# Merge gates computed inside differential attention, feed-forward tiles inside the output projection, and layer norms that centre first

**Profile.** How to read it: one execution, slowest core, us unless ns; L and a number is a source line. 1 busy time by engine, 2 the same in 40 slices (tenths; PEclk the granted TensorE clock), 3 DMA queues, 4 the chain that set the end, 5 groups by cost and what they waited for, 6 DMA issues and landing times.

```text
span 2882.3 us, 48862 instructions; the slowest of 8 cores (2874.1 to 2882.3 us)
## 1 busy us (share of the span) xinstructions
PE 2512.7 (87%) x16544; PEld 1281.2 (44%) x16544; DVE 1273.2 (44%) x2696; ACT 1166.7 (40%) x1482; POOL 775.4 (27%) x1457
## 2 busy tenths in 40 slices
PE   4967789887998799999978787897879987999997
PEld 2444454444443344444435454444544433444443
DVE  3754544355335512222675636334544473122227
ACT  2358791477223511011434697715752243100112
POOL 1144430222113600010641434202221164001008
PEclk9979899999999899999989798998989998999999
DMA  9420002500253343051564100024004434223212
GB/s 186 62 30 2 2 2 34 63 2 1 27 51 92 95 65 42 0 77 23 155 137 60 19 2 2 5 34 59 2 1 40 49 117 77 37 30 48 38 16 117
DMA packets 190496, 136.95 MB, mean 48 GB/s; under 512 B 106160, under 2 KB 175024, under 8 KB 189744
## 3 DMA queue, kind: packets, MB, share of 16 engines
q0 software_dynamic: 171760, 70.24, 21.2%
q1 hardware_dynamic: 18496, 63.59, 6.9%
HBM read 183.57 MB, written 16.78 MB: 70 GB/s over the span
## 4 chain that ended last, share of the span: by engine, by line
PE 69%; DVE 12%; ACT 8%; issue 5%; POOL 2%; DMA 2%; DVEq 1%; ACTq 0%; POOLq 0%; SPq 0%
PE ps L504 16%; PE ps L1455 11%; PE ps L1460 11%; PE ps L1475 11%; ACT PT L864 7%; PE ps L1109 4%; PE ps L799 3%; PE ps L1093 2%; PE ps L1029 2%; PE ps L1274 2%; PE ps L1268 2%; PE ps L1366 2%; DMA xf<-x 1%; DVE ac L1184 1%; PE ps L817 1%
## 5 line engine op out<-in xcount | busy, mean ns | idle before, releaser
L864 ACT ACTIVATE PT<-ps 128x1024 bf16<-128x1024 f32 (+1 forms) x496 | 437.9, 932 | 115.6 <-PE ps L799 112.7
L1490 ACT ACTIVATE sgt<-ps 128x512 bf16<-128x512 f32 x176 | 105.2, 598 | 648.6 <-PE ps L1455 648.6
L1511 DVE TENSOR_TENSOR AT<-ps,sgt 128x512 bf16<-128x512 f32 x176 | 121.8, 692 | 502.4 <-PE ps L1460 502.4
L1455 PE MATMUL ps<-h1T,wgub 128*128 128x512 bf16 x1408 | 336.0, 382 | 3.5 <-ACTq L497 3.5
L1460 PE MATMUL ps<-h1T,wgub 128*128 128x512 bf16 x1408 | 334.9, 381 | 0.0
L1475 PE MATMUL ps<-WDN,AT 128*128 128x512 bf16 x1408 | 306.8, 379 | 0.0
L1141 ACT ACTIVATE DT<-ps 128x1024 bf16<-128x1024 f32 (+1 forms) x288 | 261.0, 985 | 89.2 <-PE ps L1093 88.5
L504 PE MATMUL ps<-xT,mwbuf 128*128 128x512 bf16 x1024 | 236.2, 385 | 2.4 <-SPq L497 2.4
L1109 PE MATMUL ps<-VD,DT 128*128 128x129 bf16 x2176 | 193.4, 231 | 38.4 <-DVE ac L1184 21.7
L885 POOL TENSOR_SCALAR_AFFINE_SELECT PT<-PT 128x128 bf16<-128x128 bf16 x512 | 142.9, 305 | 297.3 <-ACT PT L864 293.8
L1455 PEld LDWEIGHTS ps<-h1T,wgub 128*128 128x128 bf16 x1408 | 138.3, 98 | 171.5 <-issue 7.3
(11 more groups left out here) (189 smaller groups left out, 3242.8 us busy)
## 6 DMA issues: line engine op xcount, KB each, us to landing
wgub<-wgu POOLq DMA_DIRECT2D x44, 512.0 KB, 5.5
xf<-x SPq DMA_DIRECT2D x32, 512.0 KB, 5.4
xt<-x SPq DMA_DIRECT2D x32, 512.0 KB, 3.5
out<-z2acc SPq DMA_DIRECT2D x32, 512.0 KB, 2.9
WDN<-wdn POOLq DMA_DIRECT2D x44, 256.0 KB, 12.7
mwbuf<-wgm POOLq DMA_DIRECT2D x32, 256.0 KB, 5.8
wbuf<-wn POOLq DMA_DIRECT2D x20, 256.0 KB, 8.4
dwbuf<-wd POOLq DMA_DIRECT2D x20, 256.0 KB, 5.3
```

The lines of the kernel that those rows point to most:

```text
L864: act.activation(out=PT[n % NPT][:, 0:st["width"]], in_=ps[:, b:b + 2, :].rearrange("p a b -> p (a b)")[:, 0:st["width"]], func=AF.Exp, sc ...
L1455: mm = pe.matmul(pb(b), lhsT=wgub[j % 3][:, k, 0:128], rhs=h1T[:, k, cs], start=k == 0, stop=k == 7)
L1490: act.activation(out=sgt[n % 2][:], in_=pb(2 * (n % 3)), func=AF.Silu).then_inc(*tick("sgt", (s, half, n)))
L1511: dve.tensor_tensor(out=AT[:, jj, tg * 512:(tg + 1) * 512], in0=pb(2 * (n % 3) + 1), in1=sgt[n % 2][:], op=ALU.mult).then_inc(*tick("AT", ...
```

**Timings so far.**

| what | value |
|---|---|
| profiled execution | 2883.75 us; span of its slowest core (core 1) 2882.3 us, cores 2874.1 to 2882.3 us |
| TensorE busy | 2512.7 us, 87% of the span |
| VectorE, ScalarE, GpSimd busy | 1273.2, 1166.7, 775.4 us |
| mean granted TensorE clock, core 1 | 0.946 of full speed |
| gate projections, one sequence | 512 matmuls, 117.9 us busy |
| output projection, one sequence | 256 matmuls, 58.8 us busy |
| GpSimd gain of the first norm, one sequence | 16 operations, 37.7 us busy |

**Computes.**

```python
gm = jax.nn.sigmoid(g_merge).reshape(B, S, 2, D)          # g_merge = x @ w_in[:, last 2048 columns]
merged = gm[:, :, 0] * (y_a @ w_branch_a) + gm[:, :, 1] * (y_b @ w_branch_b)
...
h = layer_norm(DEEPNORM_ALPHA * h + merged @ w_o, ln1_g[l], ln1_b[l])
h = layer_norm(DEEPNORM_ALPHA * h + swiglu(h, w_gate_up[l], w_down[l]), ln2_g[l], ln2_b[l])

def layer_norm(x, g, b):
    mu = x.mean(-1, keepdims=True)
    var = jnp.square(x - mu).mean(-1, keepdims=True)
    return (x - mu) * lax.rsqrt(var + LN_EPS) * g + b
```

**Modification.**

- Half of the gate tiles (channels 0 to 511 of both gates, 32 tiles) are computed during da, in PSUM bank 7, three matmuls to a step, as tanh of half the value; GpSimd then takes 0.5 t + 0.5. Merge computes the other half and pairs one ready tile with one full one.
- The drains and waits for all engines at the ends of da, mg and wo are gone; waits on single results stand in their place. The transpose of the last head follows merge's first pair.
- The residual rows are loaded straight into their place, eight ahead, during merge; wo uses two pairs of banks, and six feed-forward tiles are put between its row tiles, a seventh before its last transpose.
- Both norms: ScalarE computes (mean - x) from VectorE's statistics alone, GpSimd multiplies by the gain and computes the inverse root, and VectorE's last instruction applies b - z * root. One small GpSimd operation per tile is gone.

```diff
+FF_HEAD = [(0, 0), (1, 0), (0, 1), (1, 1), (0, 2), (1, 2), (2, 0), (2, 1), (2, 2), (0, 3), (1, 3), (2, 3)]
+
+FF_AFTER = [8, 9, 12, 13, 16, 17]
...
+EARLY = [(3, 0), (3, 1), (0, 0), (0, 1), (1, 0), (1, 1), (2, 0), (2, 1)]
...
+                slot = "turn", todo.pop(0)[0]
+            elif u < 32:
+                slot, u = ("gate", u), u + 1
+            if slot:
+                held, before = before, slot
+        st["slot"], st["held"], st["part"] = slot, held, n % 3
+    assert u == 32 and not todo
     return out
...
+        def gate(st):
+
+            u, part = st["slot"][1], st["part"]
+            t, tg = u // 4, u % 4
+            if part == 0:
+                if tg == 0:
+                    pe.wait_ge(*at(f"mwbuf{t % 4}", (s, t)))
+                seventh(st)
+            for k in range(3 * part, min(3 * part + 3, 8)):
+                mm = pe.matmul(pb(7), lhsT=mwbuf[t % 4][:, k, :], rhs=xT[:, k, tg * 512:(tg + 1) * 512], start=k == 0,
+                               stop=k == 7)
+            if part == 2:
+                mm.then_inc(*tick("gate", (s, u)))
+
+        def seventh(st):
+
+            if st["held"]:
+                kind, i = st["held"]
+                pe.wait_ge(*at("yb" if kind == "turn" else "gth", (s, i)))
...
         def turn(f):
             pe.wait_ge(*at("dy", (s, f)))
-            if f:
-                pe.wait_ge(*at("yb", (s, f - 1)))
             for qb in range(4):
                 mm = pe.transpose(out=pbf(7)[:, qb * 128:(qb + 1) * 128], in_=ydb[f % 2][:, qb, :], identity=ident[:])
             mm.then_inc(*tick("dyT", (s, f)))
 
         for n in range(len(steps) + 3):
+            kind = None
             if n < len(steps):
                 scores(n)
+                st = steps[n]
+                kind = st["slot"][0] if st["slot"] else None
+                if kind == "turn" and st["part"] == 0:
+                    seventh(st)
+                    turn(st["slot"][1])
+                if kind == "gate" and st["part"] == 2:
+                    gate(st)
             if n >= 3:
-                if steps[n - 3]["turn"] is not None:
-                    turn(steps[n - 3]["turn"])
                 values(n - 3)
-        turn(15)
...
-        end_stage(act, "act", s, "da")
+            if st["part"] == 2 and st["slot"] and st["slot"][0] == "gate":
+                u = st["slot"][1]
+                act.wait_ge(*at("gate", (s, u)))
+                if u >= 2:
+                    act.wait_ge(*at("gfix", (s, u - 2)))
+                act.activation(out=gth[u % 2][:], in_=pb(7), func=AF.Tanh, scale=0.5).then_inc(*tick("gth", (s, u)))
...
+        def gate(u):
+
+            t, tg = u // 4, u % 4
+            if t >= 2 and u % 8 == 0:
+                pool.wait_ge(*at("dqk", (s, 36 * (t // 2) - 1)))
+            pool.wait_ge(*at("gth", (s, u)))
+            pool.tensor_scalar(out=early(t)[:, tg * 512:(tg + 1) * 512], in0=gth[u % 2][:], scalar1=0.5, scalar2=0.5,
+                               op0=ALU.mult, op1=ALU.add).then_inc(*tick("gfix", (s, u)))
+            if tg == 3:
+                gate_weights(s, t + 4)
...
+    def pe_mg(s, turn):
+
+        pe.wait_ge(*at("wa", s))
+        pe.wait_ge(*at("wb", s))
+        for p in range(16):
+            i, tg = p // 4, p % 4
+            cs = slice(tg * 512, (tg + 1) * 512)
+            ready, full = 2 * p, 2 * p + 1
             for half in range(2):
-                pe.wait_ge(*at(f"mwbuf{(2 * m + half) % 4}", (s, "wab", m)))
-            for tg in range(NQ):
-                n = 4 * m + tg
-                cs = slice(tg * 512, (tg + 1) * 512)
-                b = 4 * (n % 2)
-                if n >= 2:
-                    pe.wait_ge(*at("sg0", (s, n - 2)))
-                proj(b, mwbuf[2 * m % 4], tg).then_inc(*tick("gm0", (s, n)))
-                if n >= 2:
-                    pe.wait_ge(*at("sg1", (s, n - 2)))
-                proj(b + 1, mwbuf[(2 * m + 1) % 4], tg).then_inc(*tick("gm1", (s, n)))
-                if n >= 2:
+                t = 8 + 2 * i + half
+                if tg == 0:
+                    pe.wait_ge(*at(f"mwbuf{t % 4}", (s, t)))
+                if p == 0:
+                    pe.wait_ge(*at("dexp", (s, 143)))
+                else:
+                    pe.wait_ge(*at(f"sg{half}", (s, full - 2)))
+                proj(half, mwbuf[t % 4], tg).then_inc(*tick(f"gm{half}", (s, full)))
+            for n, m, b in ((ready, i, 4), (full, i + 4, 2)):
+                if p:
                     pe.wait_ge(*at("mt0", (s, n - 2)))
+                elif n == ready:
+                    pe.wait_ge(*at("dfree", (s, 15, 2)))
                 for kc in range(4):
-                    mm = pe.matmul(pb(b + 2), lhsT=WA[:, kc, m * 128:(m + 1) * 128], rhs=YA[:, kc, cs], start=kc == 0,
+                    mm = pe.matmul(pb(b), lhsT=WA[:, kc, m * 128:(m + 1) * 128], rhs=YA[:, kc, cs], start=kc == 0,
                                    stop=kc == 3)
                 mm.then_inc(*tick("bra", (s, n)))
-                if n >= 2:
+                if p:
                     pe.wait_ge(*at("mt1", (s, n - 2)))
+                if i == 0:
+                    pe.wait_ge(*at("yb", (s, 12 + tg)))
                 for kc in range(4):
-                    mm = pe.matmul(pb(b + 3), lhsT=WB[:, kc, m * 128:(m + 1) * 128], rhs=YB[:, kc, cs], start=kc == 0,
+                    mm = pe.matmul(pb(b + 1), lhsT=WB[:, kc, m * 128:(m + 1) * 128], rhs=YB[:, kc, cs], start=kc == 0,
                                    stop=kc == 3)
                 mm.then_inc(*tick("brb", (s, n)))
-        end_stage(pe, "pe", s, "mg")
+            if p == 0:
+                pe.wait_ge(*at("gth", (s, 31)))
+                turn(15)
...
+    def z_load(s, tt):
+
+        if tt >= 8:
+            sp.wait_ge(*at("zt", (s, tt - 8)))
+        sp.dma_start(out=z(tt), in_=x_rows(s, tt)).then_inc(*land(f"xz{tt % 8}", (s, tt)))
 
     def sp_mg(s):
-        end_stage(sp, "sp", s, "mg")
+        sp.wait_ge(*at("yb", (s, 15)))
+        for tt in range(8):
+            z_load(s, tt)
...
+    def ln_centre(z_, mv_, key):
+
+        act.wait_ge(*at("lnstat", (*key, 1)))
+        act.activation(out=z_, in_=z_, func=AF.Identity, bias=mv_[:, 0:1], scale=-1.0).then_inc(*tick("lnx", key))
+
...
-        pool.wait_ge(*at("lnr", (*key, 0)))
-        pool.tensor_scalar(out=rstd_[:, 1:2], in0=mv_[:, 0:1], scalar1=-1.0, scalar2=rstd_[:, 0:1], op0=ALU.mult,
-                           op1=ALU.mult).then_inc(*tick("lnr", (*key, 1)))
-
-    def ln_level(z, rstd_, key):
-        act.wait_ge(*at("lnr", (*key, 1)))
-        act.activation(out=z, in_=z, func=AF.Identity, bias=rstd_[:, 1:2], scale=rstd_[:, 0:1]).then_inc(*tick("lnx", key))
-
-    def ln_gain(z, g_, key):
+
+    def ln_gain(z_, g_, key):
         pool.wait_ge(*at("lnx", key))
-        pool.tensor_tensor(out=z, in0=z, in1=g_[:], op=ALU.mult).then_inc(*tick("lng_p", key))
-
-    def ln_shift(z, b_, to, key):
+        pool.tensor_tensor(out=z_, in0=z_, in1=g_[:], op=ALU.mult).then_inc(*tick("lng_p", key))
+
+    def ln_shift(z_, rstd_, b_, key):
+
         dve.wait_ge(*at("lng_p", key))
-        dve.tensor_tensor(out=to, in0=z, in1=b_[:], op=ALU.add).then_inc(*tick("lnh", key))
+        dve.wait_ge(*at("lnr", (*key, 0)))
+        dve.scalar_tensor_tensor(out=z_, in0=z_, scalar=rstd_[:, 0:1], in1=b_[:], op0=ALU.mult, op1=ALU.subtract,
+                                 reverse1=True).then_inc(*tick("lnh", key))
...
-        for tt in range(NTT + 3):
+        for tt in range(NTT + 2):
             if tt < NTT:
-                b = 2 * (tt % 3)
-                if tt >= 3:
-                    pe.wait_ge(*at("zt", (s, tt - 3)))
+                b = 2 * (tt % 2)
+                if tt >= 2:
+                    pe.wait_ge(*at("zt", (s, tt - 2)))
+                else:
+                    pe.wait_ge(*at("mt1" if tt else "sg1", (s, 31)))
+                if tt % 4 == 0:
+                    pe.wait_ge(*at("mtd", (s, 25 + tt // 2)))
                 for hf in range(2):
                     if tt == 0:
                         pe.wait_ge(*at(f"wo{hf}", s))
...
                 mm.then_inc(*tick("wo", (s, tt)))
             if tt >= 3:
                 turn(tt - 3)
-        end_stage(pe, "pe", s, "wo")
+            if tt in FF_AFTER:
+                pe_ff_tile(s, 0, FF_AFTER.index(tt))
+        pe_ff_tile(s, 0, len(FF_AFTER))
+        turn(NTT - 1)
...
+    def pe_ff_tile(s, half, m):
+        jj, tg, pair = ff_tile(half, m)
+        j, b, cs = 11 * half + jj, 2 * pair, slice(tg * 512, (tg + 1) * 512)
+        before = {1: 0, 2: 1, 3: 2, 4: 3}.get(m, m - 3) if half == 0 else m - 3
+        if tg == 0:
+            pe.wait_ge(*at(f"wgub{j % 3}", (s, j)))
+        if half == 0 and m < len(FF_HEAD):
+            pe.wait_ge(*at("h1T", (s, 4 * tg + 3)))
+        if half and m < 3:
+            pe.wait_ge(*at("z2", (s, 0, 12 + m)))
+        elif half == 0 and m in (5, 6):
+            pe.wait_ge(*at("zt", (s, 9 + m)))
+        elif before >= 0:
```

(187 more changed lines are left out.)

101 lines of the change are left out of this document (36 added, 65 removed).

**Outcome.** New time over old: 0.9925, so faster.

The changed kernel takes 2859.91 us (median of four, 2857.88 to 2860.33). The ratio to the kernel before is 0.9925, 95% interval 0.9907 to 0.9942: faster by 0.75%, some 21 us, where 108 were forecast. Some executions of the kernel before and of most experiments were disturbed (one die slower at a lower clock); they are left out of every comparison here.

The account below looks back on a forecast made before the run. TensorE was taken to bound merge, but not the stages beside it. Gains of 22 (attention), 8 (drain), 19 (output projection) and 5 (clock) made 54 us a sequence, 108 for two, less a little: 2775 us, between 2738 and 2818.

Parts of the forecast that it names:

- The step that failed was attention: Attention: gates fill 22 of 31 us of idle time a sequence, so it grows by about 37 us.
- merge lost 59: Merge: half of its 117.9 us of gates a sequence moves into attention, so it shrinks by 59 us.
- waits on this bank: Attention: waits on the single shared bank take only a little off the 108 us; no size given.
- The drain at attention's end: Attention's end: its 8 us a sequence goes, since merge no longer waits for the last head's normalisation.
- Output projection: Output projection and tail: 18.4 and 8.7 us idle; feed-forward tiles fill most of the rest, 19 us gained a sequence.
- its lost operation: Output projection: GpSimd, busy 59.13 of 70 us, loses one small operation per tile, part of the 19 us.
- Clock: Two drains, after attention and output projection: the clock of 0.54 and 0.51 should rise, worth about 5 us.
- The rival with tables: Attention: tanh and exp share no table, 82 us of loads, attention grows by 101, near 2900 us; slower given 0.05.

**Why the forecast had the direction right and the size wrong.**

**Main cause.** The forecast was faster by 108 us, 54 a sequence; measured were some 21 in all. The step that failed was attention: 22 of its 31 us of idle time were to be filled by the gates, so that it would grow by 37 us a sequence while merge lost 59. It grew by 64.6 and 67.5 us (175.8 to 240.4, 175.7 to 243.2), more than the 55 us that the gates' 256 matmuls take at merge's pace, and 58 us too much in both sequences together. Two thirds of this miss come from PSUM bank 7, which gates and transposed heads now share. The forecast named waits on this bank, but put them at "a little", without a price. VectorE's copy of a finished head out of the bank stood behind 5.7 us of work on the next one; the gate waited for the bank, and the scores and values waited behind the gate. Without the transposes the changed kernel took 2803 us, 57 less; the kernel before, with the same edit, only 18 less. The 39 us between are what gates and transposes cost each other, and TensorE's waits for the shared bank, 18.4 and 18.9 us a sequence, are of that size. With the copy moved to ScalarE, nothing left out, the changed kernel took 2832 to 2835 us, about 26 less, while the kernel before gained nothing by it (2884 against 2882).

**What the idle time was.** The forecast took the idle time of a window for room that matmuls could fill. As a whole none was filled: TensorE's idle time in the first attention was 34.6 us before and 37.9 us after. With the transposes out of both kernels, the gates made attention longer by 47.5 and 45.0 us for 55 us of matmuls; idle time fell by 4 to 5 us, the rest goes with a higher clock (0.94 and 0.97 against 0.90). The waits for VectorE's copies and GpSimd's masks stayed: all waits together were 25.7 us without gates and 22.5 with them. In TensorE's program the gates stand at fixed places behind the scores or values of a step, not inside those waits. So a rival of the main cause holds in part: most of that idle time could not be filled by this order even with the bank to themselves. That another order would fill it was not tried.

**What was right, and the luck in it.** Merge shrank by 57.7 and 58.4 us against 59 (that count takes in the old wait of 2.1 us at its end and its first 16 matmuls, which took 5.76 us at the lower clock and now take 3.45). The drain at attention's end, reckoned at 8 us, gave 10.6 and 10.3 a sequence. With the ends of attention and merge put back, 10.8 and 10.4 us returned at attention's end, together as much as the whole measured gain (that run lost some 29 us more at merge's end, where its drain stood behind weight loads). The gates' move, taken by itself, cost more than it saved: 64.6 us added in attention against 57.7 saved in merge, 67.5 against 58.4. So the direction was right by a small term of the sum, and not by its largest, which came out as a loss.

**Output projection.** 19 of 27 us of idle time a sequence were to be filled by feed-forward tiles. From the first output projection to the first down projection the time fell by 7.3 and 3.0 us only. TensorE's waits for the row tiles fell from 25.4 to 14.3 us in the first sequence and from 23.6 to 15.4 in the second, but a new one of 4.8 us came, and the clock over the 7 us behind it was 0.54: the first three feed-forward weight tiles are held longer, and the fourth was loaded behind eleven down-projection loads. With those loads issued later the kernel took 2850 us, about 10 less. The forecast also took GpSimd, the busiest engine there, for the one that sets the pace, and counted on its lost operation. The chain of waits after shows otherwise:

```profile
909.51 3.47 PE ps L1479 x16
...
913.07 1.23 DVE z2acc L1518
...
915.97 1.29 DVE z2acc L1452
...
917.40 1.06 ACT hbf L1499
...
919.31 3.47 PE ps L1479 x16
```

Two row tiles take 9.8 us in a loop of TensorE, VectorE and ScalarE without GpSimd. In the kernel before, starts of the same group lie at 951.62, 961.28 and 971.06 us in that chain, the same pace, and the chain ran through GpSimd at three places of the stage only.

**Clock.** About 5 us a sequence were to come back from a higher clock in the two drains. It rose at the passage to merge (0.54 to 1.00); what that gave, 2.3 us on merge's first 16 matmuls, is in merge's count. In the projection's tail, 979 to 992 us in both kernels, it rose from 0.54 to 0.74. Attention as a whole stayed at 0.91 before, 0.92 and 0.90 after; with the copy out of the bank on ScalarE it was 0.98 and 0.95.

**The rival with tables.** The strongest way to a slower kernel was that tanh and exp would exchange ScalarE's table at every gate, 82 us of loads a sequence. It did not happen. The groups of ScalarE from attention through merge show 32 tanh passes of 594 ns without idle time ahead of them, and one load, at merge's sigmoid:

```profile
L1225 ACT ACTIVATE gth<-ps 128x512 f32<-128x512 f32 x32 | 19.0, 594 | 0.0
...
L1378 ACT ACT_TABLE_LOAD x1 | 1.3, 1283 | 3.5 <-PE ps L547 3.5
```

The Trainium skill, page "ScalarE: Activation LUTs", section "Table sets: the hidden batching unit", lists tanh in exp's set; the trace agrees.

**The sum.** Sequence 1: +64.6 - 10.6 - 57.7 - 7.3 = -11.0 us. Sequence 2: +67.5 - 10.3 - 58.4 - 3.0 = -4.2. Elsewhere, from the first down projection on through the second norm to the next sequence's attention, 8.7 us went, which the forecast had not counted and whose cause is open: 23.9 in all, the difference of the two profiled spans (2882.3 and 2858.4). Against the forecast 84 us are missing by these spans. Attention lacks 58 of them: 39 are the shared bank, 19 idle time that the gates left idle. The output projection lacks 28: about 10 are the late weights, the rest the loop that kept its pace, seen in the traces but not taken apart further. The clock lacks 10 as a term of its own and merge 2; the drain gave 5 more than reckoned and the rest of the kernel 9.

**What to carry to other kernels.**

Before matmuls are moved into idle time, list the waits that make it up and ask of each whether the moved work can run inside it, given its place in the engine's order; a busy share doesn't say. A buffer that a second user shares is only as free as its slowest reader: find where that reader's instruction stands in its engine's queue. And when tiles are reordered, count how long their weights are now held and what is loaded ahead of the next.

**What the runs showed of the hardware that was not expected.**

- A short wait can cost more than its length. Around 621 us in the changed kernel, after a TensorE wait of 2.06 us amid other short ones, the granted clock fell from 1.00 to 0.51 for the next 11 us, though TensorE was busy for 9.05 of them. Eight value products took 1.05 us instead of 0.63, three gate matmuls 1.44 instead of 0.81. Over the first attention the clock was 0.92 with the copy out of bank 7 on VectorE and 0.98 with it on ScalarE.
- With the ends of attention and merge put back, TensorE was released from merge's end only 15.69 us after its last product (13.4 in the second sequence, 2.1 in the kernel before), by GpSimd, whose last act was to issue three weight loads.
- The Trainium skill, page "PSUM — Partial Sum Buffer", section "PSUM bank collisions raise a hardware error", advises guarding PSUM with semaphores by bank and quadrant, or more simply by bank, and not by address. No run here let two engines into one bank at once; what the traces add is the price of the guard when the bank has two users: 18.4 us of TensorE waits in one attention stage.
